# The fourth team's last output products ahead of the last team's stage, and the output in four parts

## The chip, the cores and the metric

One core of one Trainium2 chip. The metric is the device time of one execution in microseconds, the median of several runs. The kernel's engines are TensorE (PE in the rows), VectorE (DVE), ScalarE (ACT), GpSimd (POOL) and SyncE (SP), which here only issues transfers.

## The reference

A decoder trunk of two layers on 256 tokens of width 1024, float32. Each layer mixes tokens with four groups of heads, then channels. In the second layer the channel mixing is a mixture of experts, and the change is in it alone:

```
logits = h @ router_w + router_b            # 256 tokens, 8 experts
top_logit, top_e = top_k(logits, 2);  top_w = softmax(top_logit)
expert(e, xb) = (silu(xb @ wg[e]) * (xb @ wu[e])) @ wd[e]     # 1024 -> 3584 -> 1024
f[token] = sum over its two experts of top_w * expert(e, h[token])
x = x + g2 * f                              # the output, (1, 256, 1024)
```

The eight experts' weights are three matrices of 14.7 MB each, so 352 MB pass through the core in this part.

## The kernel before, in words

**Teams.** Tokens are gathered by expert, and the experts are put into five teams of one or two (`TEAMS`, line 312). A team shares the 128 columns of the stationary operand: the fourth team (index 3, since the code counts from 0) has one expert with 128 rows, the fifth (index 4) has two experts with 64 rows each. Their tokens lie in the tiles `cmp_region` (odd teams) and `h_T` (even teams), so a product that reads `cmp_region` is of the fourth team and one that reads `h_T` at 128*64 of the fifth.

**Stages.** A team's hidden width of 3584 is done in four spans (`SPANS`, line 314), three of two units of 512 and one of a single unit. Teams 3 and 4 alternate, so `STAGES` ends with 16: team 3, span 2; 17: team 4, span 2; 18: team 3, span 3; 19: team 4, span 3. The last two have a single unit.

A stage has an "up" step (`moe_up`, line 1615: part 0 is the gate product, part 1 the up product, each in two halves q with loads of their own), a turn (`moe_turn`, line 1642: four transposes, for which VectorE must have made h and after which ScalarE copies the result, line 1065) and a "down" step (`moe_down`, line 1653: the output products, into banks 0 and 1, again in halves q). After a down step VectorE takes banks 0 and 1 into the team's running sum in SBUF (`run_out`, line 2206), and in the team's last stage multiplies by the gate (line 2223). The next down step waits for that (`y_taken`, line 1657).

**Return.** A team's sum goes back to the token rows by four products with the transposed choice matrix (`moe_scatter`, line 1678), one for each half of the columns and each tile of 128 tokens. VectorE adds each to x (`add_team`, line 2225). For teams 0, 1 and 2 the four returns are spread over a later stage (`RETURN_IN`, line 355; `beside`, line 1691), all through bank 7, so that each waits for the add of the one before. For team 3 they stand inside the last down step, between its halves q (lines 1662 to 1664), through banks 7, 2, 3 and 4, and for team 4 behind everything (line 1730). VectorE adds team 3's after its last `run_out` of stage 18 (lines 2394 to 2398).

**Order.** TensorE runs, for each j, up step j and then down step j-1, with the turn of stage j-1 inside up step j (lines 1713 to 1731). So it ends with up 19 (turn 18 inside), down 18, turn 19, down 19 first half, returns of team 3, down 19 second half, returns of team 4. The loads are listed in the same order (`_list_loads`, line 362) and issued by SyncE (lines 797 to 813) into a ring of 14 places of 1 MB. A load waits for the last use of the load 14 places ahead of it (`sub_used`, with the counts of `_list_uses`, line 383). Stage 18 has 4 loads for its up step and 2 for its down step; stage 19, with two experts, has 8 and 4. So the last 14 of the 336 loads are 8 of up 19, 2 of down 18, 4 of down 19.

**End.** After VectorE's last add it skips the loop for overflowing experts (lines 2404 to 2422) and raises `x_final`; SyncE, which has skipped its own, issues two transfers of 512 KB, one for each 128 tokens, and waits for both (lines 825 to 828).

Of the kernel before, what the change touches and what calls it, by code (L numbers as in the profile page):

```python
# [21 lines left out]
TT = 2  # L22
# [289 lines left out]
TEAMS = (((0, 0, 96), (1, 96, 128)), ((2, 0, 128),), ((3, 0, 96), (4, 96, 128)), ((5, 0, 128),), ((6, 0, 64), (7, 64, 128)))  # L312
# [32 lines left out]
STAGES = []  # L345
# [6 lines left out]
    _st.end = _j == len(STAGES) - 1 or STAGES[_j + 1].team != _st.team  # L352
    _st.run = sum(b.end for b in STAGES[:_j])
GATHER_A, GATHER_B = {1: (0, 1), 2: (3, 2), 3: (10, 2), 4: (11, 2)}, {1: (0, 2), 2: (4, 1), 3: (11, 1), 4: (11, 3)}
RETURN_IN = {5: 0, 12: 1, 13: 2}
PICKED_IN, WEIGHED_IN, TURNED_IN = {3: (2,), 9: (3, 4)}, {2: (0, 1), 6: (2, 3), 14: (4,)}, {2: (0, 1), 6: (2, 3), 14: (4,)}
PICKS_FOR, TURNS_FOR = {1: 2, 2: 4, 3: 6, 4: 6}, {0: 3, 2: 5, 4: 7}
SUB = 2 * RING
MOE_LOADS = []


def _list_loads():
    def add(st, part, piece, members):
        for q in range(2):
            for m in members:
                if (part, piece, q, m) not in st.load:
                    st.load[part, piece, q, m] = len(MOE_LOADS)
                    MOE_LOADS.append((st, part, piece, q, m))

    for part in range(2):  # L370
        for piece in range(STAGES[0].units):
            add(STAGES[0], part, piece, (0,))
    for j in range(len(STAGES) + 1):
        if j < len(STAGES):
            for part in range(2):
                for piece in range(STAGES[j].units):
                    add(STAGES[j], part, piece, STAGES[j].members)
        if j:
            for unit in range(STAGES[j - 1].units):
                add(STAGES[j - 1], 2, unit, STAGES[j - 1].members)  # L380


def _list_uses():

    n = 0
    for j in range(len(STAGES) + 1):
        if j < len(STAGES):
            st = STAGES[j]
            for part in range(2):
                for i in range(2 * st.units - 1):  # L390
                    n += 1
                    st.used[(part,) + divmod(i, 2)] = n
        if j:
            for i in range(2 * STAGES[j - 1].units):
                n += 1
                STAGES[j - 1].used[(2,) + divmod(i, 2)] = n


_list_loads()
# [25 lines left out]
def program(nc, t, out):  # L425
    ctx = ExitStack()
    with ctx:
# [8 lines left out]
        x = sb("x_res", [128, TT, D])  # L436
# [76 lines left out]
        at = [0]  # L513
# [204 lines left out]
        def _(sp):  # L718
# [78 lines left out]
            for n, (st, part, piece, q, m) in enumerate(MOE_LOADS):  # L797
# [11 lines left out]
                else:  # L809
# [2 lines left out]
                    dst = moe_part(st, part, piece, q, m).rearrange("p (k n) -> p k n", n=c)  # L812
                    sp.dma_start(dst, rows.rearrange("(k p) n -> p k n", p=128)).then_inc(moe_full[n % SUB], 16)  # L813

            sp.wait_ge(over_ready, 1)
            n_over = sp.value_load(overi[0:1, OVER:OVER + 1], min_val=0, max_val=OVER)
            with sp.If(n_over > 0):
                sub_used(sp, STAGES[-1], 2, 0, 1)
                with sp.Fori(0, OVER) as i:
                    with sp.If(i < n_over):  # L820
                        e = sp.value_load(overi[0:1, bass.ds(i + (OVER + 1), 1)], min_val=0, max_val=N_EXP - 1)
                        for u in range(7):
                            for j in range(3):
                                expert_load(3 * u + j, e, u, j, i * 3)
            sp.wait_ge(x_final, 2 * TT)
            for tt in range(TT):
                sp.dma_start(out[0, tt * 128:tt * 128 + 128, :], x[:, tt, :]).then_inc(out_saved, 16)
            sp.wait_ge(out_saved, 16 * TT)


        @block.gpsimd
# [269 lines left out]
        def _(pe):  # L1101
# [540 lines left out]
            def moe_turn(j, unit):  # L1642

                st = STAGES[j]
                pe.wait_ge(moe["h"], st.at + unit + 1)
                if st.at + unit:
                    pe.wait_ge(moe["T_evac"], st.at + unit)
                for q in range(4):
                    c = slice(q, 512, 4)
                    last = nc.tensor.transpose(ps[6][:, 128 * q:128 * q + 128], hbuf[:, unit, c], ident)  # L1650
                last.then_inc(moe["T"], 1)

            def moe_down(j):

                st = STAGES[j]
                if st.begin and st.run:
                    pe.wait_ge(moe["y_taken"], 2 * st.run)
                for unit in range(st.units):
                    pe.wait_ge(moe["T_evac"], st.at + unit + 1)
                    end = st.end and unit == st.units - 1  # L1660
                    for q in range(2):
                        if st is STAGES[-1] and q:
                            for n in range(4):
                                moe_scatter(st.team - 1, n, (7, 2, 3, 4)[n])
                        moe_loaded(pe, st, 2, unit, q)
                        for half in range(2):
                            for f in (2 * q, 2 * q + 1):
                                for n, (m, c0, c1) in enumerate(st.lanes):
                                    w = moe_part(st, 2, unit, q, m)
                                    last = mm(ps[half][c0:c1, :], hbT[:, unit, 128 * f + c0:128 * f + c1],  # L1670
                                              w[:, D * (f % 2) + 512 * half:D * (f % 2) + 512 * half + 512],
                                              start=st.begin and unit == 0 and f == 0, stop=end and f == 3)
                                    if half and f % 2 and n == len(st.lanes) - 1:
                                        last.then_inc(moe["used"], 1)
                            if end and half == 0 and q:
                                last.then_inc(moe["d"], 1)

            def moe_scatter(team, n, bank=7):

                half, tt = divmod(n, 2)  # L1680
                pe.wait_ge(moe["y_1" if half else "y_0"], team + 1)
                if n == 0:
                    pe.wait_ge(moe["turn_evac"], team // 2 + 1)
                if bank == 7 and team + n:
                    pe.wait_ge(moe["added"], 4 * team + n)
                elif bank == 2:
                    pe.wait_ge(moe["h"], STAGES[-1].at + 1)
                mm(ps[bank][:, :], pickT[team % 4][:, tt, :], ysum[team % 2][:, 512 * half:512 * half + 512],  # L1688
                   start=True, stop=True).then_inc(moe["scattered"], 1)
# [20 lines left out]
                        pe.wait_ge(moe["in_act"], team + 1)  # L1710
                        gather(moe, range(4, 8), BLK, banks=(7,), q=team % 2)

            for j in range(len(STAGES) + 1):

                def between(piece):
                    if j and piece < STAGES[j - 1].units:
                        moe_turn(j - 1, piece)
                    beside(j, piece)

                if j < len(STAGES):  # L1720
                    moe_up(j, 0, between)
                    moe_up(j, 1)
                    beside(j, 2)
                else:
                    moe_turn(j - 1, 0)
                if j:
                    moe_down(j - 1)
                if j < len(STAGES):
                    beside(j, 3)
            for n in range(4):  # L1730
                moe_scatter(len(TEAMS) - 1, n, (7, 2, 3, 4)[n])
            pe.wait_ge(over_ready, 1)
# [14 lines left out]
        def _(dve):  # L1747
# [619 lines left out]

            for j, st in enumerate(STAGES):
                returned = RETURN_IN.get(j)
                if returned is not None:  # L2370
                    add_team(returned, 0)
                for team in PICKED_IN.get(j, ()):
                    onehot(team, team != 3)
                for team in WEIGHED_IN.get(j, ()):
                    onehot_weighted(team, team in (1, 3, 4), int(team in (1, 3, 4)))
                if j in TURNED_IN:
                    n = TURNED_IN[j][0] // 2
                    picks_turned(moe, n + 1, do, pickT_area[n % 2][:, 0:256 * len(TURNED_IN[j])])
                for unit in range(st.units):
                    gated(j, unit)  # L2380
                if returned is not None:
                    add_team(returned, 1)
                for team, (at, hook) in GATHER_B.items():
                    if (at, hook) == (j, 1):
                        gathered_in(moe, range(4, KC), BLK, 2 * team + 2, do, into=team % 2, bank=7)
                for unit in range(st.units):
                    multiplied(j, unit)
                for team, (at, hook) in GATHER_B.items():
                    if at == j and hook > 1:
                        gathered_in(moe, range(4, KC), BLK, 2 * team + 2, do, into=team % 2, bank=7)  # L2390
                if returned is not None:
                    add_team(returned, 2)
                    add_team(returned, 3)
                if j and STAGES[j - 1].end:
                    run_out(STAGES[j - 1])
            n_over = dve.value_load(overi[0:1, OVER:OVER + 1], min_val=0, max_val=OVER)
            for n in range(4):
                add_team(len(TEAMS) - 2, n, (7, 2, 3, 4)[n])
            run_out(STAGES[-1])
            for n in range(4):  # L2400
                add_team(len(TEAMS) - 1, n, (7, 2, 3, 4)[n])
# [120 lines left out]
```

## Time and profile before

| | us |
|---|---|
| Runs | 1556.73, 1554.60, 1554.04 |
| Median | 1554.6 |
| Time of the profiled execution | 1556.7 |
| Its span | 1554.9 |
| Mean granted TensorE clock of the span | 0.981 of full speed |
| TensorE busy (matmul) | 1443.4 |
| VectorE busy | 473.4 |
| ScalarE busy | 197.6 |

The span is the stretch that the profiler shows, from the first to the last event of the core; the profiled execution's time is 1.8 us longer than its span. Times in the rows are from the span's start. A number such as x16 counts the profile's records: each float32 matmul of the code has two. A row of the timeline gives the start, the length, the line, and in brackets how long the engine was idle ahead of it and what ended the wait. Rows of one engine overlap a little, since matmuls are pipelined and their ends are modelled, so the distance from start to start is the surer duration.

### The profile page before, as it was taken

The page shows a single profiled execution, that of the slowest core. Times are in us where ns is not written, and L with a number is a line of the kernel's source. Part 1 is how long each engine was busy: PE and PEld are TensorE (multiplying, and loading weights), DVE is VectorE, ACT ScalarE, POOL GpSimd, SP SyncE. Part 2 cuts the span into 40 slices and gives each one's busy share as a digit, 9 for nine tenths or more (in the row PEclk, how much of TensorE's full clock was granted, in tenths as well). Part 3 has the DMA queues.
Part 4 walks back from the last instruction along what each step waited for, and adds up shares of the span by engine and source line. Part 5 has one row for each costly group of instructions (what it writes and reads, how often), then busy time and mean ns, then how long its engine had stood idle before and what let it go on. Part 6 is the DMA issues. An engine that isn't in the chain of part 4 may idle for free.

```text
span 1554.9 us, 17255 instructions
## 1 busy us (share of the span) xinstructions
PE 1443.4 (93%) x6928; PEld 706.5 (45%) x6928; DVE 473.4 (30%) x949; ACT 197.6 (13%) x427; POOL 3.4 (0%) x32
## 2 busy tenths in 40 slices
PE   6899899999999999989777898999999999999897
PEld 2575665555544766653222333424234434343332
DVE  4478735435434565342100011110101211100103
ACT  1123123000003132320000000000000000000000
POOL 0000000000000000000000000000000000000000
PEclk9999789999999999989999999999999999999999
DMA  9946435896775332139999999999999999999995
GB/s 344 362 146 215 151 122 178 270 327 230 293 278 199 109 110 109 55 116 360 415 409 403 414 412 412 416 412 415 408 411 399 412 412 415 410 414 413 405 404 205
DMA packets 161218, 481.64 MB, mean 310 GB/s; under 512 B 18504, under 2 KB 36296, under 8 KB 146800
## 3 DMA queue, kind: packets, MB, share of 16 engines
q1 hardware_dynamic: 159688, 478.65, 79.9%
q10 hardware_dynamic: 1448, 1.84, 0.4%
q8 instruction: 57, 0.93, 0.2%
q14 instruction: 25, 0.20, 0.0%
HBM read 479.41 MB, written 1.06 MB: 309 GB/s over the span
## 4 chain that ended last, share of the span: by engine, by line
PE 75%; DMA 15%; DVE 4%; SPq 3%; ACT 1%; issue 1%; DVEq 0%; ACTq 0%
PE bank L1634 22%; PE bank L1670 13%; PE bank L1508 9%; DMA ring<-in_moe_wu 9%; PE bank L1230 6%; PE bank L1526 5%; PE bank L1472 4%; DMA ring<-in_moe_wg 3%; PE bank L1219 3%; DMA ring<-in_moe_wd 2%; DMA ring<-in_ada_w 1%; SPq L813 1%; PE bank L1573 1%; SPq L808 1%; PE bank L1688 1%
## 5 line engine op out<-in xcount | busy, mean ns | idle before, releaser
L1634 PE MATMUL bank<-ring,h_T 128*32 128x512 f32 (+1 forms) x2240 | 300.9, 594 | 46.2 <-DMA ring<-in_moe_wu 36.3
L1670 PE MATMUL bank<-ring,m_qk_T 128*32 128x512 f32 (+2 forms) x1344 | 246.8, 594 | 14.8 <-DMA ring<-in_moe_wd 14.0
L1634 PEld LDWEIGHTS bank<-ring,h_T 128*32 128x32 f32 (+1 forms) x2240 | 92.2, 115 | 238.0 <-issue 236.4
L1634 PE MATMUL bank<-ring,cmp_region 128*128 128x512 f32 x448 | 196.3, 592 | 0.0
L1670 PEld LDWEIGHTS bank<-ring,m_qk_T 128*32 128x32 f32 (+2 forms) x1344 | 87.4, 127 | 169.8 <-issue 168.6
L1508 PE MATMUL bank<-ring,h_T 128*128 128x384 f32 (+1 forms) x448 | 156.8, 503 | 0.7 <-DVE m_s_region L2167 0.7
L1634 PEld LDWEIGHTS bank<-ring,cmp_region 128*128 128x128 f32 x448 | 84.0, 190 | 100.3 <-issue 100.3
L1230 PE MATMUL bank<-ring,h_T 128*128 128x512 f32 (+1 forms) x320 | 116.1, 512 | 0.8 <-ACT wide L919 0.5
L1508 PEld LDWEIGHTS bank<-ring,h_T 128*128 128x128 f32 x448 | 83.3, 190 | 61.3 <-issue 15.5
L2366 DVE SCALAR_TENSOR_TENSOR m_s_region<-m_s_region,bank 128x512 f32<-128x512 f32 x35 | 24.1, 688 | 255.9 <-PE bank L1634 255.9
L1065 ACT ACTIVATE m_qk_T<-bank 128x512 f32<-128x512 f32 x35 | 20.9, 597 | 637.1 <-PE bank L1650 636.4
L2360 DVE SCALAR_TENSOR_TENSOR m_s_region<-s_v,bank 128x512 f32<-128x512 f32 x20 | 13.8, 688 | 215.8 <-ACT s_v L1073 215.8
L1526 PE MATMUL bank<-ring,m_qk_T 128*128 128x512 f32 x176 | 77.9, 593 | 0.7 <-ACT m_qk_T L1022 0.7
L1230 PEld LDWEIGHTS bank<-ring,h_T 128*128 128x128 f32 x320 | 58.9, 190 | 42.2 <-issue 37.5
L2259 DVE SCALAR_TENSOR_TENSOR ada_acc<-ring,cond,ada_acc 128x512 f32<-128x512 f32 x98 | 73.7, 752 | 5.0
L1219 PE MATMUL bank<-h_T,ring 128*128 128x256 f32 x256 | 65.3, 413 | 0.0
L1472 PE MATMUL bank<-ring,h_T 128*128 128x512 f32 x128 | 60.6, 622 | 0.0
L1219 PEld LDWEIGHTS bank<-h_T,ring 128*128 128x128 f32 x256 | 52.5, 210 | 8.5 <-ACT m_s_region L921 0.7
L1526 PEld LDWEIGHTS bank<-ring,m_qk_T 128*128 128x128 f32 x176 | 33.4, 190 | 40.2 <-issue 36.4
L1472 PEld LDWEIGHTS bank<-ring,h_T 128*128 128x128 f32 x128 | 24.6, 201 | 26.3 <-issue 26.3
L988 ACT ACTIVATE prob<-prob,neg_max 128x128 f32<-128x128 f32 (+1 forms) x48 | 21.8, 454 | 95.2 <-DVE neg_max L1979 94.4
L1015 ACT ACTIVATE s_v<-bank 128x384 f32<-128x384 f32 (+1 forms) x14 | 7.1, 506 | 201.1 <-PE bank L1508 201.0
(353 smaller groups left out, 1019.5 us busy)
## 6 DMA issues: line engine op xcount, KB each, us to landing
ring<-in_moe_wg SPq DMA_DIRECT2D x112, 1024.0 KB, 20.9
ring<-in_moe_wu SPq DMA_DIRECT2D x112, 1024.0 KB, 18.4
ring<-in_moe_wd SPq DMA_DIRECT2D x112, 1024.0 KB, 19.7
ring<-in_ada_w SPq DMA_DIRECT2D x28, 1024.0 KB, 8.7
ring<-in_ada_w SPq DMA_DIRECT2D x10, 2048.0 KB, 14.1
ring<-in_w_in SPq DMA_DIRECT2D x10, 2048.0 KB, 10.8
ring<-in_ffn_wg SPq DMA_DIRECT2D x6, 1536.0 KB, 9.6
ring<-in_ffn_wu SPq DMA_DIRECT2D x6, 1536.0 KB, 9.0
```

The costliest lines, as they stand in the source:

```text
L808: sp.dma_start(moe_part(st, part, piece, q, m), src).then_inc(moe_full[n % SUB], 16)
L988: do(act.activation(e[:, a:b], e[:, a:b], ACT.Exp, bias=nmax[:, i % 4, tt:tt + 1], accum_out=lsum[:, i // H, h, tt:tt + 1]), head_exp if t ...
L1065: do(act.activation(hbT[:, unit, :], ps[6][:, :], ACT.Copy), moe["T_evac"])
L1219: last = mm(b[:, 256 * part:256 * part + 256], w[:, k, 128 * (2 * g + part):128 * (2 * g + part) + 128], hT[:, k, :], start=k == 0, stop=k ...
L1230: last = mm(b[:, 0:cols], hT[:, k, 128 * tt:128 * tt + 128], w[:, k, c0:c0 + cols], start=k == 0, stop=k == KC - 1)
L1472: last = mm(b[:, :], hT[:, k, 128 * tt:128 * tt + 128], slot_view(i, 512)[:, k, :], start=k == PAIRS_OF_K[0][0], stop=k == PAIRS_OF_K[3][1])
L1508: last = mm(ps[5 - part if f is ffn else 4 + part][:, 0:w], hT[:, k, 128 * st.tile:128 * st.tile + 128], view_at(slot, w)[:, k, :], start= ...
L1526: last = mm(ps[st.y + half][:, :], hbT[:, j % 2, 128 * q:128 * q + 128], down_at(st.slots[2], st.w)[:, q, 512 * half:512 * half + 512], st ...
L1634: last = mm(b[c0:c1, :], xT[st.team % 2][:, k, c0:c1], w, start=k == 0, stop=k == KC - 1)
L1670: last = mm(ps[half][c0:c1, :], hbT[:, unit, 128 * f + c0:128 * f + c1], w[:, D * (f % 2) + 512 * half:D * (f % 2) + 512 * half + 512], st ...
L2259: ins = STT(a, w, cond[:, 4 * i + k:4 * i + k + 1], a, ALU.mult, ALU.add)
L2366: do(STT(hbuf[:, unit, :], hbuf[:, unit, :], 0.5, ps[(5, 3)[unit]][:, :], ALU.mult, ALU.mult), moe["h"])
```

## The change

The steps are written out once as a list, `STEPS`, in which the last three, up 19, down 18, down 19, are put in the order down 18, up 19, down 19. Loads, uses and TensorE's loop follow the list. Team 3's sum is finished at the start of stage 19 and its four returns take places 0 to 3 of stage 19 (`RETURN_IN[19] = 3`), all through bank 7. SyncE issues four transfers of 128 rows and 512 columns, each behind the add that finishes its part, ahead of the overflow check; the two whole transfers remain inside the overflow branch.

```diff
-RETURN_IN = {5: 0, 12: 1, 13: 2}
+RETURN_IN = {5: 0, 12: 1, 13: 2, 19: 3}
...
+STEPS = []
+for _j in range(len(STAGES) + 1):
+    if _j < len(STAGES):
+        STEPS.append(("up", _j))
+    if _j:
+        STEPS.append(("down", _j - 1))
+STEPS[-3:] = [STEPS[-2], STEPS[-3], STEPS[-1]]
...
-    for j in range(len(STAGES) + 1):
-        if j < len(STAGES):
-            for part in range(2):
-                for piece in range(STAGES[j].units):
-                    add(STAGES[j], part, piece, STAGES[j].members)
-        if j:
-            for unit in range(STAGES[j - 1].units):
-                add(STAGES[j - 1], 2, unit, STAGES[j - 1].members)
+    for what, j in STEPS:
+        for part in (0, 1) if what == "up" else (2,):
+            for piece in range(STAGES[j].units):
+                add(STAGES[j], part, piece, STAGES[j].members)
...
+            for n in range(2 * TT):
+                half, tt = divmod(n, 2)
+                sp.wait_ge(moe["added"], 4 * (len(TEAMS) - 1) + n + 1)
+                sp.dma_start(out[0, tt * 128:tt * 128 + 128, 512 * half:512 * half + 512], x[:, tt, 512 * half:512 * half + 512]).then_inc(out_saved, 16)
+
             sp.wait_ge(over_ready, 1)
             n_over = sp.value_load(overi[0:1, OVER:OVER + 1], min_val=0, max_val=OVER)
             with sp.If(n_over > 0):
...
-            sp.wait_ge(x_final, 2 * TT)
-            for tt in range(TT):
-                sp.dma_start(out[0, tt * 128:tt * 128 + 128, :], x[:, tt, :]).then_inc(out_saved, 16)
-            sp.wait_ge(out_saved, 16 * TT)
+                sp.wait_ge(x_final, 2 * TT)
+                sp.wait_ge(out_saved, 16 * 2 * TT)
+                for tt in range(TT):
+                    sp.dma_start(out[0, tt * 128:tt * 128 + 128, :], x[:, tt, :]).then_inc(out_saved, 16)
+                sp.wait_ge(out_saved, 16 * 3 * TT)
+            sp.wait_ge(out_saved, 16 * 2 * TT)
...
                     for q in range(2):
-                        if st is STAGES[-1] and q:
-                            for n in range(4):
-                                moe_scatter(st.team - 1, n, (7, 2, 3, 4)[n])
                         moe_loaded(pe, st, 2, unit, q)
...
-            for j in range(len(STAGES) + 1):
+            for at, (what, j) in enumerate(STEPS):
+                ahead = what == "up" and j and ("down", j - 1) not in STEPS[:at]
 
                 def between(piece):
-                    if j and piece < STAGES[j - 1].units:
+                    if ahead and piece < STAGES[j - 1].units:
                         moe_turn(j - 1, piece)
                     beside(j, piece)
 
-                if j < len(STAGES):
+                if what == "up":
                     moe_up(j, 0, between)
                     moe_up(j, 1)
                     beside(j, 2)
-                else:
-                    moe_turn(j - 1, 0)
-                if j:
-                    moe_down(j - 1)
-                if j < len(STAGES):
-                    beside(j, 3)
+                    if not ahead:
+                        beside(j, 3)
+                    continue
+                if STEPS[at - 1] != ("up", j + 1):
+                    moe_turn(j, 0)
+                moe_down(j)
+                if STEPS[at - 1] == ("up", j + 1):
+                    beside(j + 1, 3)
...
             for j, st in enumerate(STAGES):
                 returned = RETURN_IN.get(j)
+                early = STEPS[-3] == ("down", j - 1)
+                if early:
+                    run_out(STAGES[j - 1])
                 if returned is not None:
                     add_team(returned, 0)
...
-                if j and STAGES[j - 1].end:
+                if j and STAGES[j - 1].end and not early:
                     run_out(STAGES[j - 1])
             n_over = dve.value_load(overi[0:1, OVER:OVER + 1], min_val=0, max_val=OVER)
-            for n in range(4):
-                add_team(len(TEAMS) - 2, n, (7, 2, 3, 4)[n])
             run_out(STAGES[-1])
```

`_list_uses` changes in the same way as `_list_loads`. ScalarE's code is unchanged.

## Rows read from the trace of the kernel before

**Rows 1.** The page's head and its first part

```profile
span 1554.9 us, 17255 instructions
PE 1443.4 (93%) x6928; PEld 706.5 (45%) x6928; DVE 473.4 (30%) x949; ACT 197.6 (13%) x427; POOL 3.4 (0%) x32
```

**Rows 2.** The page's second part, granted clock and DMA in 40 slices

```profile
PEclk9999789999999999989999999999999999999999
DMA  9946435896775332139999999999999999999995
```

**Rows 3.** Timeline of TensorE from down 17 to the end: start, us, records, idle before

```profile
1491.00 13.95 PE L1670 MATMUL bank<-ring,m_qk_T 128*64 128x512 f32 x64
1504.79 3.63 PE L1634 MATMUL bank<-ring,h_T 128*64 128x512 f32 x16
1508.35 0.75 PE L1650 MATMUL bank<-const,m_s_region 128*128 128x128 f32 x4
1510.19 3.65 PE L1634 MATMUL bank<-ring,h_T 128*64 128x512 f32 x16 [1.09 <-DMA ring<-in_moe_wg]
1515.61 3.65 PE L1634 MATMUL bank<-ring,h_T 128*64 128x512 f32 x16 [1.77 <-DMA ring<-in_moe_wu]
1521.08 3.65 PE L1634 MATMUL bank<-ring,h_T 128*64 128x512 f32 x16 [1.82 <-DMA ring<-in_moe_wu]
1524.67 7.13 PE L1670 MATMUL bank<-ring,m_qk_T 128*128 128x512 f32 x16
1531.64 0.63 PE L1650 MATMUL bank<-const,m_s_region 128*128 128x128 f32 x4
1533.05 3.65 PE L1670 MATMUL bank<-ring,m_qk_T 128*64 128x512 f32 x16 [0.78 <-DVE rel_bias_tiles L2219]
1536.63 3.70 PE L1688 MATMUL bank<-rel_bias_tiles 128*128 128x512 f32 x8
1540.27 3.65 PE L1670 MATMUL bank<-ring,m_qk_T 128*64 128x512 f32 x16
1543.85 3.70 PE L1688 MATMUL bank<-f_qk_T,ada_acc 128*128 128x512 f32 x8
```

**Rows 4.** DMA and engines in stretches of the end: busy, clock, DMA share, GB/s

```profile
1476.00:1491.00 15.00, 15.00 (x41) 6.85 (x40) 1.38 (x2) 1.79 (x3) 0.00 (x0) 1.00 1.02 420
...
1522.00:1530.00 8.00, 8.00 (x27) 3.29 (x24) 0.69 (x1) 0.00 (x0) 0.00 (x0) 1.00 0.99 409
1530.00:1535.00 5.00, 4.22 (x19) 2.04 (x19) 2.77 (x4) 0.60 (x1) 0.00 (x0) 1.00 0.55 233
1535.00:1544.00 9.00, 9.00 (x33) 3.00 (x30) 4.15 (x6) 0.00 (x0) 0.00 (x0) 1.00 0.00 0
```

**Rows 5.** Timeline of VectorE, the same stretch

```profile
1505.07 0.69 DVE L2219 TENSOR_TENSOR f_qk_T<-bank,f_qk_T 128x512 f32<-128x512 f32 x1 [1.02 <-PE bank L1670]
...
1537.80 0.69 DVE L2230 TENSOR_TENSOR x_res<-bank,x_res 128x512 f32<-128x512 f32 x1 [4.47 <-PE bank L1688]
...
1545.49 2.87 DVE L2230 TENSOR_TENSOR x_res<-bank,x_res 128x512 f32<-128x512 f32 x4
```

**Rows 6.** The two output transfers (line 827): issue ns, start, time to landing

```profile
L827 SPq DMA_DIRECT2D out<-x_res x2: 354/388/422, 1548.7 to 1549.1; - x2
...
DMA to landing us min/median/max: 2.7/4.0/5.4
```

**Rows 7.** SyncE's longest wait at the end: us, times, longest

```profile
SPq L827 <- DVEq L2423: 32.2, 1, 32.2
```

**Rows 8.** Timeline of ScalarE, the copy after turn 19

```profile
1532.35 0.60 ACT L1065 ACTIVATE m_qk_T<-bank 128x512 f32<-128x512 f32 x1 [17.83 <-PE bank L1650]
```

**Rows 9.** Timeline of TensorE at an earlier return, in stage 13

```profile
1258.97 1.02 PE L1688 MATMUL bank<-f_qk_T,rel_bias_tiles 128*128 128x512 f32 x2
1259.93 7.09 PE L1634 MATMUL bank<-ring,h_T 128*64 128x512 f32 x32
```

**Rows 10.** SyncE's reading of the overflow count (line 816): duration, start

```profile
L816 SPq TENSOR_LOAD <-overflow_experts x1: 265/265/265, 1515.8 to 1515.8; - x1
```

More of the change, by code:

```diff
@@ L372, in _list_loads @@
             add(STAGES[0], part, piece, (0,))
-    for j in range(len(STAGES) + 1):
-        if j < len(STAGES):
-            for part in range(2):
-                for piece in range(STAGES[j].units):
-                    add(STAGES[j], part, piece, STAGES[j].members)
-        if j:
-            for unit in range(STAGES[j - 1].units):
-                add(STAGES[j - 1], 2, unit, STAGES[j - 1].members)
+    for what, j in STEPS:
+        for part in (0, 1) if what == "up" else (2,):
+            for piece in range(STAGES[j].units):
+                add(STAGES[j], part, piece, STAGES[j].members)
 def _list_uses():
     n = 0
-    for j in range(len(STAGES) + 1):
-        if j < len(STAGES):
[L388 to L392, printed above, removed]
-        if j:
-            for i in range(2 * STAGES[j - 1].units):
+    for what, j in STEPS:
+        st = STAGES[j]
+        for part in (0, 1) if what == "up" else (2,):
+            for i in range(2 * st.units - (part < 2)):
                 n += 1
-                STAGES[j - 1].used[(2,) + divmod(i, 2)] = n
+                st.used[(part,) + divmod(i, 2)] = n
 _list_loads()
@@ L1711, in beside @@
                         gather(moe, range(4, 8), BLK, banks=(7,), q=team % 2)
-            for j in range(len(STAGES) + 1):
+            for at, (what, j) in enumerate(STEPS):
+                ahead = what == "up" and j and ("down", j - 1) not in STEPS[:at]
                 def between(piece):
-                    if j and piece < STAGES[j - 1].units:
+                    if ahead and piece < STAGES[j - 1].units:
                         moe_turn(j - 1, piece)
                     beside(j, piece)
-                if j < len(STAGES):
+                if what == "up":
                     moe_up(j, 0, between)
@@ L1723, in _ @@
                     beside(j, 2)
-                else:
-                    moe_turn(j - 1, 0)
-                if j:
-                    moe_down(j - 1)
-                if j < len(STAGES):
-                    beside(j, 3)
+                    if not ahead:
[6 more added lines that the diff above has]
+                    beside(j + 1, 3)
             for n in range(4):
```

## The prediction

> **What bounds the kernel now.** I read the page's head first: TensorE is busy for 93% of the span and VectorE for 30% [rows 1]. That alone would say TensorE. The slices correct it: from slice 19 on the DMA share is 9 in every slice but the last [rows 2], so in the expert part loads and products run side by side, and the timeline of TensorE must tell which of them waits. In up 19 it is TensorE: three of the four pieces begin after an idle time that ends with a load, at 1510.19, 1515.61 and 1521.08 [rows 3]. Behind 1521.08 TensorE waits for no load again. So the kernel's end is a chain with two parts. Up to 1521.08 the load stream sets the time; from there on it is a fixed sequence on TensorE, then VectorE, then the output transfers. That sequence, start to start [rows 3]: the last piece of up 19, 3.59; down 18, 6.97; turn 19 and the wait for its copy, 1.41; first half of down 19, 3.58; team 3's four returns, 3.64; second half of down 19, 3.58; sum 22.77, to 1543.85. Then VectorE finishes team 4's sum and four adds, which end at 1545.49 + 2.87 = 1548.36 [rows 5]. The output's issues start at 1548.7 and 1549.1, the slower lands 5.4 us after its issue, at 1554.5 [rows 6], and the span ends at 1554.9 [rows 1].
>
> The stretches show what the chain wastes. The loads' bytes run at 409 GB/s up to 1530, at 233 up to 1535 and not at all from there [rows 4], while TensorE is fully busy from 1535 to 1544. Work that needs no late load (down 18 and team 3's return, 10.6 us) is done after the last load that TensorE waited for.
>
> **The load stream after the change.** All of the last 14 loads reuse places freed by down 17 or earlier, so the new order changes which bytes go when, not the time at which a place is free. The two loads of down 18 now go ahead of the eight of up 19, so the latter come later by 2.1 MB at 409 GB/s [rows 4], 5.1 us. The last piece of up 19 can then start at 1521.08 + 5.1 = 1526.2. From both sides: no less than 5.0, at the 420 GB/s of the stretch from 1476, no more than the 5.47 between the piece starts 1515.61 and 1521.08, if these two loads take as long as a pair of up 19. I take 5.1, since it is the rate in the very stretch in which loads of down steps run. The end of the stream does not move.
>
> **TensorE up to there.** Down 17's last product is followed at 1504.79 by turn 18, which now stands alone. By the same sequence at turn 19, copy included, down 18 starts 1.41 later [rows 3, 8], at 1506.20. It also waits for down 17's sum to be taken: VectorE starts the second half at 1505.07 + 0.69 = 1505.76 to end it [rows 5], in time. The pair of loads in this place of the stream was there for the product at 1504.79, so down 18 waits for none. It lasts 6.97, to 1513.17. Three pieces of up 19 take 3.56 each (1504.79 to 1508.35 [rows 3]) and the first two returns 0.96 each [rows 9], to 1525.77. The load's 1526.2 is later, so the turn's exposed 1.41, and the two returns too, are hidden; the cover left is 0.4 us. If that is gone, each further microsecond on this path costs one. The loads of the second and third piece, by their starts now plus 5.1, are there at 1515.3 and 1520.7, and TensorE wants them at 1517.7 and 1522.2.
>
> VectorE's work in this stage is off the path: two sums and two gate multiplications at 0.69 begin when down 18 has half ended and are over by some 1515, ahead of return 0 at 1516.7. Return 1 waits for the add of return 0, which stands in front of `gated` in VectorE's list; that add ends by 1518.6, and the gate product it would delay ends at 1521.3.
>
> **Behind the last piece.** It starts at 1526.2 and takes 3.59, to 1529.8. Return 2 follows. Return 3 goes through the same bank, so it waits for VectorE's add of return 2, and this is **the wait that the change adds**: queued behind it on TensorE are turn 19 and down 19, the whole rest. VectorE multiplies h first (free by 1530.6), the add starts 1.17 after the return's start (1536.63 to 1537.80 [rows 3, 5]), takes 0.69, and so return 3 starts at 1531.7. It takes 0.9, turn and copy 1.41, both halves of down 19 2 x 3.58: 1531.7 + 0.9 + 1.41 + 7.16 = 1541.2, against 1543.85. The loads of down 19 are all in by about 1535 [rows 4], and its second half needs its two at 1537.6. **Gain 2.7.** Without the wait at bank 7 it would have been 3.6 or so.
>
> The tail on VectorE is unchanged: the last add ends at 1548.36 - 2.7 = 1545.7.
>
> **The output.** Adds end 0.72 apart, and an issue takes 0.35 to 0.42 [rows 6], so SyncE keeps up; SyncE has waited 32.2 us there [rows 7], so nothing else is queued. The first three parts leave while VectorE still adds. The last is issued 0.1 after its add instead of 0.3, since VectorE's branch and `x_final` are out of the path: 1545.8. Its landing is not shown by any row; the bounds are 2.7, less 0.65 for half the bytes (2.05), and 5.4 [rows 6]. I take 2.7, the row of a transfer that found the engines idle, as this one will, rather than that of one behind another. So it lands at 1548.5, and with the 0.4 from landing to span's end it is 1548.9. **Gain 3.3 from the output.** SyncE's reading of the overflow count (0.27 [rows 10]) and its branch now lie beside that landing and cost nothing; if the landing were instant, under 1 us.
>
> **Sum:** 1554.9 - 2.7 - 3.3 = 1548.9, that is 6.0 off the span. The profiled execution took 1556.7, 1.8 more than its span, so it would be 1550.7. It is the slowest of the three runs; the median is 1554.6, and less 6.0 that is **1548.6**.
>
> **The rivals.**
>
> A, *the last landing stays slow.* The 5.4 is not queueing but what the last write to the output costs. For it: there are only two output transfers, and it was the last that took 5.4. Against it: the first, with twice the bytes of a part, took 2.7. Output gain 0.6, time 1554.6 - 2.7 - 0.6 = 1551.3. Chance 15%.
>
> B, *the reordering gives nothing, the output gives 3.3.* TensorE or the stream is late by 2.7 or more in up 19: the cover is only 0.4, and two returns, the turn and the wait for down 17's sum all lie on it. For it: the small cover. Against it: each term is a measured start-to-start distance. Time 1551.3. Chance 12%.
>
> C, the other side: *the four parts follow one another*, each complete before the next gets on. The place is the output, from the first issue at 1545.7 - 2.1 = 1543.6. The price is a landing for each part. At 2.9 (two transfers in the 5.8 from 1548.7 to 1554.5 [rows 6]) they end at 1555.2, with the 0.4 at 1555.6 in the span, which is the time of now. It decides from 3.5 us a part on, where the span ends 3.1 later than now; at 5.4 a part it ends at 1565.6, and the time is 1565.3. Against it: SyncE does not wait between them, and the engines had idle room. Chance 8%, of it 6% slower.
> The Trainium skill (DMA: Bandwidth & Descriptors, Rules for kernel authors) wants large transfers, small ones coalesced, and gives each a fixed cost of about 2.0 us, which speaks against cutting 512 KB into 256 KB; by its own formula a part is an estimated 2.6 us, and four in a row, an estimated 10.4, would end the span at 1554.4, without a gain from the output. The trace agrees for the first transfer (2.7) and not for the second (5.4).
>
> D, *the change does not do what it says*, for instance because ScalarE's unchanged list holds TensorE back. Its list has the copy of turn 18 ahead of stage 19's tanh, which fits both orders, so 3%, at 1554.6.
>
> **The numbers.** Forecast 62%, A 15%, B 12%, C 8%, D 3%. A measurement of this kernel can tell about 0.2%, 3.1 us, from no change. The forecast's gain of 6.0 is twice that: 60 faster, 2 same. A and B gain 3.3, just past the bound: 10 and 5, 6 and 6. C: 2 same, 6 slower. D: 3 same. Together faster 0.76, same 0.18, slower 0.06. The lower end takes the landing at 2.05 (0.65 less), no wait at bank 7 (0.9) and the runs' own 0.6 below the median: 1546.4. The upper takes A and B at 1551.3 and the scatter of the runs above it: 1552.4. C and D lie outside.
>
> **What would show it.** Right: down 18 starts at about 1506.2 with no load waited for; the last piece of up 19 starts after a load at 1526.2; a gap of about 1.0 between returns 2 and 3; down 19 without returns, ending near 1541.2; four issues on SyncE 0.72 apart; the last landing under 3 us, end near 1548.9. Wrong: a last piece of up 19 that waits for nothing (TensorE late), idle time in down 19 for a load, landings spaced by 3 us, or a last one of 5.

## The result, and the profile after

| | before | after |
|---|---|---|
| Median of 20 runs each, us | 1554.7 | 1550.56 |
| Ratio, 95% interval | 1 | 0.9967 [0.9958, 0.9976] |
| Span of the profiled execution, us | 1554.9 | 1549.5 |

The ratio is 5.1 us of 1554.6, with an interval of 3.7 to 6.5; the plain difference of the two medians, 4.1, lies inside it. The gain is clear of the 0.2% that could be told from none, and 0.9 us under the forecast of 6.0.

The timeline of TensorE from down 17, as in [rows 3]. L1674 is now the line of the down step, L1641 of the up step, L1692 of the return, L1657 of the turn:

```profile
1490.74 13.95 PE L1674 MATMUL bank<-ring,m_qk_T 128*64 128x512 f32 x64
1504.63 0.75 PE L1657 MATMUL bank<-const,m_s_region 128*128 128x128 f32 x4
1506.16 7.11 PE L1674 MATMUL bank<-ring,m_qk_T 128*128 128x512 f32 x16 [0.78 <-DVE f_qk_T L2226]
1513.19 3.65 PE L1641 MATMUL bank<-ring,h_T 128*64 128x512 f32 x16
1516.78 1.13 PE L1692 MATMUL bank<-rel_bias_tiles 128*128 128x512 f32 x2
1517.83 3.65 PE L1641 MATMUL bank<-ring,h_T 128*64 128x512 f32 x16
1521.42 1.13 PE L1692 MATMUL bank<-rel_bias_tiles 128*128 128x512 f32 x2
1522.47 7.09 PE L1641 MATMUL bank<-ring,h_T 128*64 128x512 f32 x32
1529.49 1.12 PE L1692 MATMUL bank<-rel_bias_tiles 128*128 128x512 f32 x2
1531.56 1.10 PE L1692 MATMUL bank<-rel_bias_tiles 128*128 128x512 f32 x2 [0.95 <-DVE x_res L2237]
1532.49 0.63 PE L1657 MATMUL bank<-const,m_s_region 128*128 128x128 f32 x4
1533.91 7.09 PE L1674 MATMUL bank<-ring,m_qk_T 128*64 128x512 f32 x32 [0.78 <-issue]
1540.93 3.70 PE L1692 MATMUL bank<-f_qk_T,ada_acc 128*128 128x512 f32 x8
```

ScalarE's copy after turn 18 (its line is now 1072), which ends last ahead of down 18 (at 1506.06; the row of down 18 names VectorE, whose sum had ended at 1505.50):

```profile
1505.46 0.60 ACT L1072 ACTIVATE m_qk_T<-bank 128x512 f32<-128x512 f32 x1 [20.68 <-PE bank L1657]
```

The three load waits of [rows 3] are gone. One row of up 19 holds two pieces (x32): the last piece no longer waits for anything. The returns stand singly, and between the third and fourth there is the idle 0.95 that VectorE's add ends. Down 19 is one row.

VectorE's last four adds, and the four output transfers (durations in ns, then us), as in [rows 5, 6]:

```profile
1542.56 2.87 DVE L2237 TENSOR_TENSOR x_res<-bank,x_res 128x512 f32<-128x512 f32 x4
```

```profile
L818 SPq DMA_DIRECT2D out<-x_res x4: 332/350/1137, 1543.3 to 1545.5; - x4
...
DMA to landing us min/median/max: 2.6/3.0/3.6
```

The first three issues take 0.33 to 0.35 us, the last one 1.14. That is not what makes its landing 3.6: in `output_only` below every issue takes 0.33 to 0.35, and the last landing is 3.5.

**How to compare profiles here.** The start of down 17 moves between 1482.5 and 1492.6 from one profiled execution to another, for reasons that lie ahead of the changed part of the program; from there on, identical code takes the same time within 0.1 us. So two distances are read from each: from down 17's start to the end of the last add, and from there to the span's end (the tail).

| kernel | ratio, 95% interval | down 17 to last add | tail |
|---|---|---|---|
| before | 1 | 57.36 | 6.54 |
| after | 0.9967 [0.9958, 0.9976] | 54.69 | 4.07 |
| after_again | 0.9973 [0.996, 0.9986] | 54.68 | 4.06 |
| order_only | 0.9977 [0.9965, 0.9989] | 54.69 | 6.53 |
| output_only | 0.9983 [0.9974, 0.9992] | 57.29 | 3.97 |
| extra1 | 0.998 [0.9966, 0.9993] | 56.40 | 4.05 |
| bank3 | 0.9961 [0.9949, 0.9972] | 53.50 | 3.99 |
| turn_mid | 0.9947 [0.9934, 0.9959] | 53.04 | 4.07 |
| turn_early | 0.9963 [0.9948, 0.9978] | 54.95 | 3.99 |
| both_turns | 0.9939 [0.9925, 0.9953] | 53.00 | 4.05 |
| two_rows | 0.9974 [0.9959, 0.999] | 54.68 | 4.05 |
| late_returns | 0.9959 [0.9944, 0.9974] | 54.40 | 4.07 |
| no_branch | 0.995 [0.993, 0.997] | 54.69 | 2.56 |
| order_no_branch | 0.9969 [0.9955, 0.9982] | 54.68 | 4.46 |

Each ratio is against the kernel before on the same chip. The change's spans differ by 5.4: 2.67 from the reordering, 2.47 from the output, and 0.26 from ahead of down 17.

### The profile page after: what moved, and what is told of

The parts are those of the page before. It is cut to its first block, busy times and chain, and to the rows that moved or that the text cites. A ratio compares the mean times of both kernels' runs of the same rounds, so it can differ in the third digit from the quotient of the medians.

```text
span 1549.5 us, 17259 instructions
## 1 busy us (share of the span) xinstructions
PE 1443.2 (93%) x6928; PEld 705.7 (46%) x6928; DVE 473.4 (31%) x949; ACT 197.6 (13%) x427; POOL 3.4 (0%) x32
## 4 chain that ended last, share of the span: by engine, by line
PE 75%; DMA 14%; DVE 5%; SPq 3%; ACT 1%; issue 1%; DVEq 0%; ACTq 0%
PE bank L1641 23%; PE bank L1674 13%; PE bank L1515 10%; DMA ring<-in_moe_wu 8%; PE bank L1237 6%; PE bank L1533 5%; PE bank L1479 4%; DMA ring<-in_moe_wg 3%; PE bank L1226 2%; DMA ring<-in_moe_wd 2%; DMA ring<-in_ada_w 1%; SPq L813 1%; PE bank L1580 1%; SPq L808 1%; DVE ada_acc L1779 1%
## 5 line engine op out<-in xcount | busy, mean ns | idle before, releaser
L1641 PE MATMUL bank<-ring,h_T 128*32 128x512 f32 (+1 forms) x2240 | 300.6, 594 | 41.5 <-DMA ring<-in_moe_wu 32.6
L1674 PE MATMUL bank<-ring,m_qk_T 128*32 128x512 f32 (+2 forms) x1344 | 246.5, 594 | 15.6 <-DMA ring<-in_moe_wd 14.0
L1641 PEld LDWEIGHTS bank<-ring,h_T 128*32 128x32 f32 (+1 forms) x2240 | 91.3, 115 | 234.3 <-issue 232.6
L1641 PE MATMUL bank<-ring,cmp_region 128*128 128x512 f32 x448 | 196.3, 592 | 0.0
L1674 PEld LDWEIGHTS bank<-ring,m_qk_T 128*32 128x32 f32 (+2 forms) x1344 | 87.7, 127 | 169.5 <-issue 168.3
L1641 PEld LDWEIGHTS bank<-ring,cmp_region 128*128 128x128 f32 x448 | 84.0, 190 | 100.3 <-issue 100.3
```

The costliest lines, as they stand in the source:

```text
L1641: last = mm(b[c0:c1, :], xT[st.team % 2][:, k, c0:c1], w, start=k == 0, stop=k == KC - 1)
```

## The experiments

### The two halves of the change, each alone

The changed kernel again, for comparison.

> The changed kernel once more, beside the others. Theory (2.7 us from the reordering, 2.5 from the output): ratio about 0.9967, span near 1549.5, last piece of up 19 without a load wait, last output part landing 2.7 to 3.6 us after its issue. Rival (the last landing is luck, anything from 2.7 to 5.4): a last landing above 4 us here.

Tail 4.06, last landing 3.6 once more, so the landing is not luck.

`order_only` is the changed kernel with the old output:

```diff
-            for n in range(2 * TT):
-                half, tt = divmod(n, 2)
-                sp.wait_ge(moe["added"], 4 * (len(TEAMS) - 1) + n + 1)
-                sp.dma_start(out[0, tt * 128:tt * 128 + 128, 512 * half:512 * half + 512], x[:, tt, 512 * half:512 * half + 512]).then_inc(out_saved, 16)
...
+            sp.wait_ge(x_final, 2 * TT)
+            for tt in range(TT):
+                sp.dma_start(out[0, tt * 128:tt * 128 + 128, :], x[:, tt, :]).then_inc(out_saved, 16)
+            sp.wait_ge(out_saved, 16 * TT)
```

> The new order with the old output (two whole transfers behind x_final). Theory: the last add ends 2.7 us earlier than before, the last landing is again some 5.4 us after its issue, gain 2.7, ratio 0.998. Rival (the reordering gives nothing, all comes from the output): last add where it was, ratio 1.000. Rival (the 5.4 was luck): the second whole transfer lands after 3.5 us, and the gain is 4.6.

The first theory holds to a tenth: 54.69 against 57.36 is 2.67 off, and the tail stays at 6.53, with the second transfer landing after 5.4 again:

```profile
L827 SPq DMA_DIRECT2D out<-x_res x2: 358/390/422, 1537.5 to 1537.9; - x2
...
DMA to landing us min/median/max: 2.7/4.1/5.4
```

`output_only` is the kernel before with the four output parts, put in by the same lines the other way round.

> The old order with four output parts. Theory: the last add ends at 1548.4 as before, the last part lands 3.6 us after its issue, gain 2.5, ratio 0.9984. Rival (parts one after another): landings 3 us apart, no gain. Rival (a small part lands as fast as the first one): 2.7, gain 3.3.

Last add where it was (57.29), tail 3.97, 2.57 off; the landings:

```profile
L818 SPq DMA_DIRECT2D out<-x_res x4: 333/340/353, 1546.1 to 1548.3; - x4
...
DMA to landing us min/median/max: 2.6/2.6/3.5
```

Parts do not follow one another at 3 us each: with issues 0.7 apart none takes over 3.5. The two halves' gains add up.

### What sets the start of the last piece of up 19

`extra1` repeats return 1's product twice ahead of it:

```diff
+                for _ in range(2 if team == len(TEAMS) - 2 and n == 1 else 0):
+                    mm(ps[bank][:, :], pickT[team % 4][:, tt, :], ysum[team % 2][:, 512 * half:512 * half + 512], start=True, stop=True)
                 mm(ps[bank][:, :], pickT[team % 4][:, tt, :], ysum[team % 2][:, 512 * half:512 * half + 512],
```

> In the changed kernel the product of return 1 is done three times over (the two extra ones are overwritten), some 1.75 us more TensorE work ahead of the last two pieces of up 19. Theory (TensorE, not the load, sets the start of the last piece now): the end moves by all of it, last add 1.75 later than in the changed kernel, ratio 0.9978. Rival (the load of the last piece sets it, as forecast, with a cover of 0.4): 1.35 or less.

```profile
1521.32 1.98 PE L1693 MATMUL bank<-rel_bias_tiles 128*128 128x512 f32 x4
1523.14 1.02 PE L1694 MATMUL bank<-rel_bias_tiles 128*128 128x512 f32 x2
1524.10 7.09 PE L1641 MATMUL bank<-ring,h_T 128*64 128x512 f32 x32
```

From return 1's start to the next piece it is 2.78 instead of 1.05 (1521.42 to 1522.47), 1.73 more, and the last add comes 56.40 - 54.69 = 1.71 later. All of it is on the path: TensorE ends last there.

`late_returns` goes the other way. It takes returns 0 and 1 from ahead of the last piece and puts all four behind up 19, through banks 7, 2, 3 and 5, with turn 19 in the middle:

```diff
-                if j in RETURN_IN:
+                if j == len(STAGES) - 1:
+                    for n in {2: (0, 1), 3: (2, 3)}.get(at, ()):
+                        moe_scatter(RETURN_IN[j], n, (7, 2, 3, 5)[n])
+                elif j in RETURN_IN:
                     moe_scatter(RETURN_IN[j], at)
...
```

The rest of the edit moves turn 19 between the two pairs and VectorE's four adds behind its loop over the stages.

> All four returns of team 3 stand behind up 19: 0 and 1 through banks 7 and 2, then turn 19, then 2 and 3 through banks 3 and 5. TensorE's path to the last piece of up 19 is 2.1 us shorter. Theory (the loads are within 0.5 us of TensorE there): TensorE now waits for loads, and the last piece starts only some 0.4 earlier than in the changed kernel, counted from down 17's start. Rival (no load near): it starts 2.1 earlier. Behind it, returns and turn take about 1 us less than 0.95 + 0.94 + 1.41 + 1.05 of the changed kernel's order, ratio about 0.996.

```profile
1515.08 10.85 PE L1641 MATMUL bank<-ring,h_T 128*64 128x512 f32 x48
1527.69 3.65 PE L1641 MATMUL bank<-ring,h_T 128*64 128x512 f32 x16 [1.76 <-DMA ring<-in_moe_wu]
1531.27 2.11 PE L1692 MATMUL bank<-rel_bias_tiles 128*128 128x512 f32 x4
1533.22 0.63 PE L1657 MATMUL bank<-const,m_s_region 128*128 128x128 f32 x4
1533.69 1.88 PE L1692 MATMUL bank<-rel_bias_tiles 128*128 128x512 f32 x4
1535.50 7.09 PE L1674 MATMUL bank<-ring,m_qk_T 128*64 128x512 f32 x32
```

The load wait is back at the last piece (1.76). In this profile down 17 starts at 1492.63, so the last piece starts 35.06 after it. In the changed kernel it is up 19's second part, 1522.47, plus half of the 7.02 to the next start, 1525.98, that is 35.24. TensorE and the load are there within 0.2 us of each other, TensorE the later, so the last piece gains 0.18 where some 0.4 was expected. What I expected behind it, about 1 us less, came out as 0.2 less: from the end of up 19 to down 19 it is 4.42 in the changed kernel (1529.49 to 1533.91) and 4.23 here (1531.27 to 1535.50). The waits are gone, but four returns now stand there instead of two, and they fill the time.

### The wait that the change added

`bank3` gives return 3 a bank of its own:

```diff
-                    moe_scatter(RETURN_IN[j], at)
+                    moe_scatter(RETURN_IN[j], at, 3 if (j, at) == (len(STAGES) - 1, 3) else 7)
...
-                    add_team(returned, 3)
+                    add_team(returned, 3, 3 if j == len(STAGES) - 1 else 7)
```

> Return 3 goes through bank 3 instead of bank 7, so it need not wait for the add of return 2. Theory (the wait of 0.95 us between returns 2 and 3 lies on the path): down 19 starts 0.95 earlier against the last piece of up 19, last add 0.95 earlier than in the changed kernel, ratio 0.996. Rival (VectorE's h for turn 19 or the copy becomes the bound): under 0.3 us.

```profile
1526.96 1.98 PE L1692 MATMUL bank<-rel_bias_tiles 128*128 128x512 f32 x4
1528.78 0.63 PE L1657 MATMUL bank<-const,m_s_region 128*128 128x128 f32 x4
```

The two returns have become one row without idle time, and from return 2 to turn 19 it is 1.82 instead of 3.00 (1529.49 to 1532.49). The last add comes 1.19 earlier: the 0.95 of idle, and 0.2 by which return 2 takes less when another product follows at once (its row is 1.12 long in the changed kernel; here the two take 0.91 each).

`turn_mid` is `bank3` with turn 19 between the two returns:

```diff
                     beside(j, 2)
+                    if j == len(STAGES) - 1:
+                        moe_turn(j, 0)
                     if not ahead:
                         beside(j, 3)
...
-                if STEPS[at - 1] != ("up", j + 1):
+                if STEPS[at - 1] != ("up", j + 1) and j < len(STAGES) - 1:
                     moe_turn(j, 0)
```

> As with bank 3, and turn 19 stands between returns 2 and 3, so that return 3 runs while ScalarE copies the turned h. Theory: 0.95 from the bank and 0.8 from the cover of the copy, 1.75 us off the changed kernel's end, ratio 0.9956. Rival (the copy wait is no longer than return 3 anyway, but turn 19 waits for h): 0.95 only.

```profile
1529.34 1.13 PE L1692 MATMUL bank<-rel_bias_tiles 128*128 128x512 f32 x2
1530.31 0.72 PE L1657 MATMUL bank<-const,m_s_region 128*128 128x128 f32 x4
1530.86 1.02 PE L1692 MATMUL bank<-rel_bias_tiles 128*128 128x512 f32 x2
1531.81 7.38 PE L1674 MATMUL bank<-ring,m_qk_T 128*64 128x512 f32 x32
```

The last add comes 1.65 earlier than in the changed kernel. Return 2 covers VectorE's multiplication of h, and return 3 covers ScalarE's copy.

Down 19 itself takes 7.32 from start to start (1531.81 to 1539.13), where the changed kernel has 7.02. Its second half starts at 1535.54, 0.25 later than in a row without a break, and the last of its loads lands just ahead of that, at 1535.4, 17.7 us after its issue at 1517.7:

```profile
L808 SPq DMA_DIRECT2D ring<-in_moe_wd x1: 1323/1323/1323, 1517.7 to 1517.7; - x1
...
DMA to landing us min/median/max: 17.7/17.7/17.7
```

So this kernel has reached the end of the load stream: a shorter path on TensorE ahead of that half gains next to nothing more, and one longer by up to 0.25 costs nothing.

`turn_early` is the changed kernel with turn 18 inside down 17:

```diff
                 for unit in range(st.units):
                     pe.wait_ge(moe["T_evac"], st.at + unit + 1)
+                    if j == len(STAGES) - 3 and unit == 1:
+                        moe_turn(j + 1, 0)
...
-                if STEPS[at - 1] != ("up", j + 1):
+                if STEPS[at - 1] != ("up", j + 1) and j == len(STAGES) - 1:
                     moe_turn(j, 0)
```

> Turn 18 stands inside down 17, between its two units, so that its copy is covered. TensorE's path to the last piece of up 19 is shorter by 0.9 us (the wait for the copy), while the turn's own 0.6 stays. Theory (load and TensorE are within 0.4 us of each other there): the last piece now waits for its load, a gain of 0.4 only. Rival (no load near): 0.9.

```profile
1489.96 7.09 PE L1676 MATMUL bank<-ring,m_qk_T 128*64 128x512 f32 x32
1496.98 0.75 PE L1657 MATMUL bank<-const,m_s_region 128*128 128x128 f32 x4
1497.66 7.09 PE L1676 MATMUL bank<-ring,m_qk_T 128*64 128x512 f32 x32
1505.61 7.13 PE L1676 MATMUL bank<-ring,m_qk_T 128*128 128x512 f32 x16 [0.86 <-DVE f_qk_T L2228]
```

Neither theory: 0.26 later. The copy's wait is gone and another stands in its place. Down 18 writes the banks that down 17 has just filled, so it waits for VectorE's `run_out` of stage 17, 0.86 us that the turn and its copy had covered. Down 18 now starts 15.65 after down 17 (15.42 in the changed kernel). A cover was taken away, not a wait.

`both_turns` is `turn_mid` with that edit.

> Bank 3, turn 19 between the returns, and turn 18 inside down 17 together. Theory: 1.75 + 0.4 = 2.1 us off the changed kernel, last add at about 1543.3, ratio 0.9953. Rival (the parts don't add up): no more than turn_mid alone.

53.00 against 53.04 for `turn_mid` alone: the rival holds, the early turn adds nothing. It does not cost its 0.26 either: the last load would have held TensorE up by as much (down 19 is back at 7.02, from 1532.33 to 1539.35). Its ratio is the lowest with the branch kept, but its interval and `turn_mid`'s overlap and the timelines do not tell them apart. Both end earlier than the changed kernel by the timelines, by 1.65 and 1.69; by the ratios their intervals just overlap with its own.

### What the last landing is made of

`two_rows` issues two transfers of the old size right behind the third and the fourth add:

```diff
-            for n in range(2 * TT):
-                half, tt = divmod(n, 2)
-                sp.wait_ge(moe["added"], 4 * (len(TEAMS) - 1) + n + 1)
-                sp.dma_start(out[0, tt * 128:tt * 128 + 128, 512 * half:512 * half + 512], x[:, tt, 512 * half:512 * half + 512]).then_inc(out_saved, 16)
+            for tt in range(TT):
+                sp.wait_ge(moe["added"], 4 * (len(TEAMS) - 1) + 2 + tt + 1)
+                sp.dma_start(out[0, tt * 128:tt * 128 + 128, :], x[:, tt, :]).then_inc(out_saved, 16)
```

> The changed kernel with two output transfers of 512 KB, each for 128 tokens, issued behind the third and the fourth add with no branch between. Theory A (the size of the last part counts, and so does what shares a DMA engine with it): from the last add's end to the span's end 4.07 us in the changed kernel become 5 to 6.2. Theory B (all of the output's gain was the branch, 0.2 us, and the earlier start, not the size): 4.1, ratio as for the changed kernel, 0.997.

Tail 4.05, as with four parts, which is theory B's number. But its list of causes was short: an earlier start and a branch of 0.2 don't make 2.5, and that the size earned nothing does not follow, as will be seen.

The trace has the rest. In `order_only` the two transfers keep the engines full up to 1540.9; then, view by view, the page's DMA part for three stretches that follow on each other:

```profile
q8 instruction: 1, 0.02, 30.2%
q1 hardware_dynamic: 17, 0.01, 14.2%
```

```profile
DMA packets 0, 0.00 MB, mean 0 GB/s; under 512 B 0, under 2 KB 0, under 8 KB 0
```

```profile
DMA packets 5, 0.02 MB, mean 8 GB/s; under 512 B 1, under 2 KB 1, under 8 KB 5
```

The first stretch is 1540.9 to 1541.1: the last data packets of most engines, their semaphore packets, and one packet of the queue "instruction", 16 KB, which started there and took 0.97 us (30.2% of 16 engines for 0.2 us). In the second, 1541.1 to 1541.7, nothing starts. In the third, from 1541.7, come five packets, 16 KB and one semaphore packet, the rest of one engine's share, and then the transfer counts as landed. By this order of the packets, one engine of sixteen was behind the others by the time of one instruction fetch.

The changed kernel has such a fetch too, in the middle of its parts: the first view is of 1545.2 to 1545.4. The second is of 1547.9 to 1548.25, when all but the last few packets are done; there the output queue keeps 6.2% of 16 engines busy, which is one engine:

```profile
q8 instruction: 1, 0.02, 28.8%
```

```profile
q1 hardware_dynamic: 5, 0.01, 6.2%
```

In `two_rows` no fetch falls among the packets of the output. Its 16 KB fetches start at 1542.9, before the first of them, and at 1546.9, behind the last; from 1543.85 to 1546.85 the page has one queue:

```profile
q1 hardware_dynamic: 287, 1.05, 88.0%
```

So its equal tail comes of two things that cancel: larger parts, and no fetch among them.

`no_branch` and `order_no_branch` leave out the loop for overflowing experts on SyncE, ScalarE, TensorE and VectorE, with the read of its count and its branch; the loop isn't entered with these inputs. One engine's part of the edit:

```diff
-            n_over = dve.value_load(overi[0:1, OVER:OVER + 1], min_val=0, max_val=OVER)
...
-            with dve.If(n_over > 0):
-                with dve.Fori(0, OVER) as i:
...
```

> The changed kernel without the branch for overflowing experts on all engines (it leaves out that handling; it isn't entered with these inputs). Theory (a 16 KB instruction fetch shares one DMA engine with the last output part and holds its packets back): the last landing after 2.7 us instead of 3.6, last add to span end 3.1 instead of 4.07. Rival (3.6 is what the last part of four costs): 4.0 as before.

> The new order with the old output, without the overflow branch (the handling left out, not entered). Theory (the fetch made the second whole transfer land 1.9 us late): it lands 3.5 us after its issue, not 5.4, and last add to span end is 4.5, not 6.5. Rival (a whole transfer behind another takes 5.4 by itself): 6.3.

The landings of `no_branch`, then of `order_no_branch`:

```profile
DMA to landing us min/median/max: 2.0/2.0/2.1
```

```profile
DMA to landing us min/median/max: 2.6/3.1/3.6
```

From 1546 to the end `order_no_branch` has one queue at work:

```profile
DMA packets 288, 1.05 MB, mean 283 GB/s; under 512 B 32, under 2 KB 32, under 8 KB 288
...
q1 hardware_dynamic: 288, 1.05, 70.9%
```

With two whole transfers the second lands after 3.6 instead of 5.4 and the tail falls by 2.07, from 6.53 to 4.46. With four parts every one lands after 2.0 to 2.1 and the tail falls by 1.51, to 2.56, more than the 0.97 expected. Only now does the size show. With no fetch in the way the last landing is 3.6 for 512 KB (here, and in `two_rows` with its branches) and 2.0 for 256 KB. Of the 1.90 between the two tails the later issue of the two whole transfers is some 0.4: `two_rows`, which issues right behind the adds, has 4.05. That `two_rows` keeps its branches and lands as `order_no_branch` does speaks for the fetch and against the branches as such. The Trainium skill (Runtime: NRT & Kernel Launch, Instruction fetch mechanics) says that each engine's code is fetched in blocks of 16 KiB through a DMA queue and that a branch out of the window forces a fetch; the trace agrees in the size and in what the branch's removal takes away. The page calls the cost of a block boundary mostly hidden; here the engine that branched lost little (from the last add's end to the first issue it is 0.31 us in `order_only` and 0.14 in `order_no_branch`), and the last output transfer landed 1.5 to 1.8 us later when a fetch fell among its packets. Which engine's fetch it was stays open, since all four branches were taken out together. The records name the queue of a packet and not its DMA engine, so that the fetch holds one engine's packets back rests on the order of the packets and on `two_rows`; a fetch alone was not moved by itself. What decides when the fetch falls was not looked into.

## Why the prediction was right, and where not

**Right, the bound before and the size of the reordering.** Loads up to the last piece of up 19, then a fixed sequence: `order_only` gives 2.67 for the 2.65 that the sum had (1541.2 against 1543.85). Down 18 started 15.42 after down 17 (15.20 forecast) and waited for no load. The load stream's end did not move: from 1530 to 1535 the DMA moves 223 GB/s (233 before), and next to nothing behind that.

**Wrong, what ends last at the last piece.** The forecast had the load at 1526.2 and TensorE at 1525.77, with 0.4 of cover, and named a last piece that waits for nothing as a sign of being wrong. TensorE came last, and the piece waits for nothing. The terms were each a little small: down 17 13.89, not 13.79; turn and copy 1.53, not 1.41; down 18 7.03, not 6.97; each of two returns 1.05, not 0.96. From down 17's start TensorE is there at 35.24 and the load at 35.06 (35.2 forecast), so the gain came out right by the luck of a near tie, and `extra1` shows the cover to be nil: a further microsecond there costs one. Rival B's mechanism, TensorE late, was therefore at work, but by 0.2 and not by the 2.7 that B needed.

**Right, the added wait.** The gap between returns 2 and 3 is 0.95 ("about 1.0"), and taking it away gives 1.19 (the forecast had 0.9).

**Wrong in size, the output: 3.3 forecast, 2.47 measured.** The term that was mis-sized is the last landing. The forecast took 2.7, the row of a transfer on idle engines; it took 3.6. The other terms held: the issue just behind the last add, 0.4 at the end. The sentence behind the choice failed: it took the engines to be idle, and an instruction fetch was on one of them. Neither was rival A's reading right, that 5.4 is what a last write costs: without the branches it is 3.6 for 512 KB and 2.0 for 256 KB. The sentence that SyncE's check and branch beside the landing "cost nothing" is in doubt: with the branches gone on all engines the tail is 1.51 shorter, and how much of that is SyncE's is not shown.

**Rival C** is out: landings 2.6, 3.0 (median) and 3.6 at issues some 0.7 apart. The rule for large transfers of the Trainium skill (DMA: Bandwidth & Descriptors, Rules for kernel authors) did not bite at 256 KB. The formula on that page of the Trainium skill (Anatomy of one DMA) is fitted to transfers issued by GpSimd, while these are issued by SyncE; its estimate of 2.6 for a part is met by the shortest landing of the changed kernel, 2.6, and without the branches it is 2.0. **Rival D** is out by the timeline.

The sum missed by 0.9 of 6.0, nearly all in that one term; the median, 1550.56, lies in the range.

## What to carry to other kernels

Where the last loads bound a kernel, look for work that needs only early loads and stands behind the last wait: moving it ahead is worth its length until TensorE and the loads arrive together, and here 8.8 us of such work (down 18 and two of the four returns) gave 2.7, because the last piece's start moved 5.2 the other way and the move added a wait of 0.95. At a near tie, ask of each wait you remove which one lies under it: under the copy's wait lay the one for VectorE to take the banks, and under the last waits on TensorE lay the last load. And look at what all queues carry beside the last transfer, the instruction queue too: with two whole transfers the branches near the end cost 2.07 us of tail, and the transfers' size and later issue 1.90.

## What the hardware showed that was not expected

- A 16 KB instruction fetch among the packets of an output transfer goes with one of 16 engines' shares being late: the last landing is 5.4 us with it and 3.6 without it for 512 KB, 3.6 and 2.0 for 256 KB.
- A single return product between two halves of up 19 takes a little more than one of two in a row: 1.05 from start to next start for each of two single ones, 1.82 for two in a row.
- The end part repeats within 0.1 us from execution to execution (54.68 or 54.69 in six profiles with this order), while the start of down 17 varies by 10 us. What ahead of it varies was not looked into.
